# A layer step on 8 cores: loads in a chain, pooling in single steps, output adds on GpSimd, and 16 unused matmuls

### Which function is being tuned?

```python
h = rmsnorm(x, norm_gain) * (1.0 + scale) + shift        # scale, shift, gate from silu(c) @ w_ada
a, ga, u, v, gb, ma, mb = split(h @ w_in)
ya = (pooled(a) - a) @ pool_w + pool_b                    # trailing means over 2, 4, 8, 16 positions, 4 groups
ya = ya * pool_scale * silu(ga)
v  = layernorm(gelu(v)) * ln_g + ln_b
yb = gelu(u) * (tril(sgu_w) @ v + sgu_b) * silu(gb)       # chunks of 128 positions
merged = sigmoid(ma) * (ya @ w_branch_a) + sigmoid(mb) * (yb @ w_branch_b)
x = x + gate * (merged @ w_out)
y = rmsnorm(x, final_gain)
```

### Which lines change?

- Loads of the rows: tile 4 waits for w_a's load (before: for the last shift weights), tile 8 for w_v's, tile 12 for tile 11's.
- 16 matmuls of 512 columns (stage `warm`) into a PSUM bank that nobody reads, after the shift matmuls and before the first a group.
- Pooling is cut into single steps, one after each piece of u, then of gb (one a group) and ga, and VectorE's operations there become `scalar_tensor_tensor` with a factor of 1. The gating of all groups moves from u to gb.
- Output: both halves of the residual add are on GpSimd (before: one on VectorE), the root of a tile comes behind the adds of the next, and a tile waits only for the merged piece with its last column. The mean's 1/D moves into ScalarE's Square.

```diff
-    order += [... ("mod", "shift"), ("E", 0), ("E", "s"), ("W", "v")]
+    order += [... ("mod", "shift"), ("warm", 16), ("E", 0), ("E", "s"), ("W", "v")]
...
+    pool_order = [(g, half) for g in range(4) for half in (1, 0)]
+    steps = [("pool", g, half, i) for g, half in pool_order for i in range(g + 2)]
     for g in range(4):
         for p in range(5):
-            order += [("u", g, p)]
-            if g > 0 and p < 4:
-                order += [("sgu", g - 1, p)]
-            if g > 1 and p == 4:
-                order += [("pool", g - 2, 1), ("pool", g - 2, 0)]
+            order += [("u", g, p)] + steps[:1]
+            steps = steps[1:]
     order += [("W", "ma1"), ("sgu", "s")]
     for g in range(4):
         for p in range(5):
-            order += [("gb", g, p)]
-            if g == 0 and p < 4:
-                order += [("sgu", 3, p)]
-            if g in (1, 2) and p == 0:
-                order += [("pool", g + 1, 1), ("pool", g + 1, 0)]
+            order += ([("sgu", g, p)] if p < 4 else steps[:1]) + [("gb", g, p)]
+            steps = steps[1:] if p == 4 else steps
...
-            order += [("ga", g, p)]
+            order += [("ga", g, p)] + steps[:1]
+            steps = steps[1:]
...
+            elif stage == "warm":
+                bk = bank("warm", "bank", "warm")
+                for i in range(at_[0]):
+                    ins = e.matmul(bk[:, :], ident_b[:, :], slot_of["scale0"][:, i % 8, :], start=True, stop=True)
+                ins.then_inc(s("bank"), up("bank", "warm"))
...
-                pe.wait_ge(s("merged"), at("merged", (7, 4)))
+                pe.wait_ge(s("merged"), at("merged", (7, next(p for p in range(5) if columns(t).stop <= PIECES[p][1]))))
...
+        def add(out, x, y):
+            return e.scalar_tensor_tensor(out, x, 1.0, y, ALU.mult, ALU.add)
...
-                e.tensor_tensor(dst[:, 0:L + 1024 - c0], new, old, ALU.add).then_inc(s("p_step"), up("p_step", (g, half, i)))
+                add(dst[:, 0:L + 1024 - c0], new, old).then_inc(s("p_step"), up("p_step", (g, half, i)))
...
-                e.tensor_tensor(ug[:, g, c0:c0 + 512], ug[:, g, c0:c0 + 512], s_mid[n % 2][:, :, :].rearrange("p i t -> p (i t)"), ALU.mult).then_inc(
-                    s("us"), up("us", (g, b)))
+                e.scalar_tensor_tensor(ug[:, g, c0:c0 + 512], ug[:, g, c0:c0 + 512], 1.0, s_mid[n % 2][:, :, :].rearrange("p i t -> p (i t)"),
+                                       ALU.mult, ALU.mult).then_inc(s("us"), up("us", (g, b)))
...
-                dve.wait_ge(s("gated"), at("gated", (t, 1)))
-                e.tensor_tensor(x_out[t][0:P, 512:D], x_out[t][0:P, 512:D], gt[0:P, :], ALU.add).then_inc(s("x_new1"), up("x_new1", t))
...
-                P, gt = rows[t], gated[(2 * outs.index(t)) % 4]
-                pool.wait_ge(s("gated"), at("gated", (t, 0)))
-                e.tensor_tensor(x_out[t][0:P, 0:512], x_out[t][0:P, 0:512], gt[0:P, :], ALU.add).then_inc(s("x_new0"), up("x_new0", t))
+                P, n = rows[t], outs.index(t)
+                for hh in range(2):
+                    half = slice(hh * 512, (hh + 1) * 512)
+                    pool.wait_ge(s("gated"), at("gated", (t, hh)))
+                    e.tensor_tensor(x_out[t][0:P, half], x_out[t][0:P, half], gated[(2 * n + hh) % 4][0:P, :], ALU.add).then_inc(
+                        s("x_new"), up("x_new", (t, hh)))
+
+            elif stage == "fin":
+                t = at_[0]
                 pool.wait_ge(s("yy"), at("yy", t))
-                root(t, ss2[0:P, t:t + 1], ms2[0:P, t:t + 1], r2[0:P, t:t + 1], "r2", P, 1.0 / D)
+                root(r2[0:rows[t], t:t + 1], ss2[0:rows[t], t:t + 1], "r2", t)
...
-                if t == 4:
-                    sp.wait_ge(s("d_shift1"), 16)
+                if t in (4, 8, 12):
+                    behind = {4: "d_a", 8: "d_v", 12: "d_x11"}[t]
+                    sp.wait_ge(s(behind), 16)
```

More of the change, by code:

```diff
@@ L182, in emit @@
     negh = const("negh", [128, 1], F32)
-    ss, ms, rr, ve, rstd, ss2, ms2, r2 = [const(n, [128, 17], F32) for n in ("ss", "ms", "rr", "ve", "rstd", "ss2", "ms2", "r2")]
+    ss, rr, rstd, ss2, r2 = [const(n, [128, 17], F32) for n in ("ss", "rr", "rstd", "ss2", "r2")]
     mv = const("mv", [128, 17, 2], F32)
@@ L249, in emit @@
     order += [("X", t) for t in (0, 1, 2, 3, SAMPLE)]
-    order += [("T", 0), ("T", "s"), ("mod", "scale"), ("mod", "shift"), ("E", 0), ("E", "s"), ("W", "v")]
+    order += [("T", 0), ("T", "s"), ("mod", "scale"), ("mod", "shift"), ("warm", 16), ("E", 0), ("E", "s"), ("W", "v")]
     order += [("a", 0)] + [("X", t) for t in (4, 5, 6, 7)] + [("T", 1), ("E", 1), ("W", "u"), ("const", "load")]
@@ L448, in pe_program @@
                 pe.wait_ge(s("pooled"), at("pooled", (g, 0)))
+                pe.wait_ge(s("pooled"), at("pooled", (g, 1)))
                 e.matmul(bk[:, 0:c1 - c0], pool_w_bf[:, g, :], apool[:, g, c0:c1], start=True, stop=True).then_inc(
@@ L515, in act_program @@
                     out = xn_s
-                e.activation(out[0:P, :], x_in[t][0:P, :], AF.Square, accum_out=ss[0:P, t:t + 1]).then_inc(s("xx"), up("xx", t))
+                e.activation(out[0:P, :], x_in[t][0:P, :], AF.Square, scale=D ** -0.5, accum_out=ss[0:P, t:t + 1]).then_inc(s("xx"), up("xx", t))
             elif stage == "E" and at_[0] != "s":
@@ L583, in act_program @@
                 P = rows[t]
-                act.wait_ge(s("x_new0"), at("x_new0", t))
-                act.wait_ge(s("x_new1"), at("x_new1", t))
+                act.wait_ge(s("x_new"), at("x_new", (t, 1)))
                 if t != 8:
                     act.wait_ge(s("yy"), at("yy", outs[outs.index(t) - 1]))
-                e.activation(jk[0:P, :], x_out[t][0:P, :], AF.Square, accum_out=ss2[0:P, t:t + 1]).then_inc(s("yy"), up("yy", t))
+                e.activation(jk[0:P, :], x_out[t][0:P, :], AF.Square, scale=D ** -0.5, accum_out=ss2[0:P, t:t + 1]).then_inc(s("yy"), up("yy", t))
     def dve_program(e):
@@ L595, in full, with pool_step @@
             return bank_of[key]
-        def pool_half(g, half):
+        def add(out, x, y):
+            return e.scalar_tensor_tensor(out, x, 1.0, y, ALU.mult, ALU.add)
+        def pool_step(g, half, i):
             w, L = WINDOWS[g], NS + half * 1024
-            steps = g + 1
-            src, n = apool[:, g, :], 0
-            for i in range(steps):
+            base = L - (w - (2 << (i - 1))) if i else 0
+            if i:
+                dve.wait_ge(s("p_step"), at("p_step", (g, half, i - 1)))
+            if i <= g:
                 far = 1 << i
-                c0 = L - (w - 2 * far)
-                dst = pt[i % 2]
+                c0, dst = L - (w - 2 * far), pt[i % 2]
                 if i == 0:
-                    if (g, half) != (0, 1):
-                        dve.wait_ge(s("pooled"), at("pooled", (g, "high") if half == 0 else (g - 1, 0)))
+                    if (g, half) != pool_order[0]:
+                        before = pool_order[pool_order.index((g, half)) - 1]
+                        dve.wait_ge(s("pooled"), at("pooled", before))
                     new, old = apool[:, g, c0:L + 1024], apool[:, g, c0 - 1:L + 1023]
                 else:
-                    dve.wait_ge(s("p_step"), at("p_step", (g, half, i - 1)))
+                    src = pt[(i - 1) % 2]
                     new, old = src[:, c0 - base:L + 1024 - base], src[:, c0 - far - base:L + 1024 - far - base]
-                e.tensor_tensor(dst[:, 0:L + 1024 - c0], new, old, ALU.add).then_inc(s("p_step"), up("p_step", (g, half, i)))
-                src, base = dst, c0
-            dve.wait_ge(s("p_step"), at("p_step", (g, half, steps - 1)))
+                add(dst[:, 0:L + 1024 - c0], new, old).then_inc(s("p_step"), up("p_step", (g, half, i)))
+                return
+            src = pt[g % 2]
             if half == 0:
@@ L619, in pool_half @@
                 dve.wait_ge(s("p_first"), at("p_first", g))
-            e.scalar_tensor_tensor(apool[:, g, L:L + 1024], apool[:, g, L:L + 1024], -float(w), src[:, 0:1024], ALU.mult, ALU.add).then_inc(
-                s("pooled"), up("pooled", (g, "high" if half else "low")))
+            ins = e.scalar_tensor_tensor(apool[:, g, L:L + 1024], apool[:, g, L:L + 1024], -float(w), src[:, 0:1024], ALU.mult, ALU.add)
             if half == 0:
                 dve.wait_ge(s("psum"), at("psum", 0))
-                e.scalar_tensor_tensor(apool[:, g, 0:NS], aT[:, g, 0:NS], 1.0 - w, psumT[:, g, :], ALU.mult, ALU.add).then_inc(
-                    s("pooled"), up("pooled", (g, 0)))
+                ins = e.scalar_tensor_tensor(apool[:, g, 0:NS], aT[:, g, 0:NS], 1.0 - w, psumT[:, g, :], ALU.mult, ALU.add)
+            ins.then_inc(s("pooled"), up("pooled", (g, half)))
         for stage, *at_ in order:
@@ L691, in dve_program @@
                 g_, mean, inv = vg[n % 3][0:P, :], mv[0:P, t, 0:1], rstd[0:P, t:t + 1]
+                dve.wait_ge(s("mv"), at("mv", t))
```

(25 more changed lines are left out.)

### What did one profiled run look like?

One profiled execution on the slowest core, in us unless ns is written; L12 is line 12 of the kernel. 1 busy time (PEld: TensorE's weight loads), 2 busy tenths in 40 slices (PEclk: granted clock), 3 DMA queues, 4 the chain that ended last, 5 costly groups with the idle time before them and its releaser, 6 DMA issues.

```text
span 510.4 us, 7264 instructions; the slowest of 8 cores (506.7 to 510.4 us)
## 1 busy us (share of the span) xinstructions
PE 415.8 (81%) x2402; PEld 223.7 (44%) x2402; DVE 250.8 (49%) x359; ACT 146.3 (29%) x274; POOL 151.1 (30%) x205
## 2 busy tenths in 40 slices
PE   1211686959999949939999999999999998999940
PEld 1211333435466525515555555555555554444420
DVE  1102125654467999993432222222223232799996
ACT  3202563634323413212332222222221211222221
POOL 4200314343240038920012222222421212444442
PEclk9999869889999979978999999999999999999995
DMA  8999999907579006050004200000990002943233
GB/s 200 167 156 212 195 229 200 195 9 90 69 100 167 11 1 84 0 82 1 3 0 57 37 1 0 1 2 1 111 139 0 1 0 39 301 202 123 94 136 148
DMA packets 27990, 45.49 MB, mean 89 GB/s; under 512 B 1464, under 2 KB 21424, under 8 KB 27937
## 3 DMA queue, kind: packets, MB, share of 16 engines
q0 software_dynamic: 19792, 19.92, 29.7%
q1 hardware_dynamic: 8161, 25.10, 15.8%
HBM read 56.13 MB, written 9.27 MB: 128 GB/s over the span
## 4 chain that ended last, share of the span: by engine, by line
PE 63%; DVE 13%; DMA 12%; issue 6%; POOL 3%; ACT 1%; SPq 1%; DVEq 0%; POOLq 0%; ACTq 0%
PE pbk L351 34%; PE pbk L491 12%; DMA w_v<-w_in 10%; PE pbk L462 5%; DVE pt L613 5%; PE pbk L467 5%; PE pbk L402 4%; DMA xins<-xs 2%; DVE s_mid L726 1%; DVE st L685 1%; DVE xlo L785 1%; POOL rr L795 1%; DVE apool L620 1%; POOL rstd L795 1%; DVE gated L777 1%
## 5 line engine op out<-in xcount | busy, mean ns | idle before, releaser
L836 POOL TENSOR_TENSOR mergedT<-sma,smb 128x412 bf16<-128x412 bf16 (+1 forms) x40 | 38.6, 965 | 168.2 <-DVE smb L753 168.2
L750 DVE TENSOR_TENSOR sma<-pbk,sma 128x412 bf16<-128x412 f32 (+1 forms) x40 | 23.5, 588 | 115.5 <-PE pbk L462 115.5
L491 PE MATMUL pbk<-w_out,mergedT 128*128 128x512 bf16 (+1 forms) x272 | 60.8, 387 | 2.2 <-POOL mergedT L836 2.2
L351 PE MATMUL pbk<-hT,w_ma 128*128 128x412 bf16 (+1 forms) x320 | 62.4, 338 | 0.0
L351 PE MATMUL pbk<-hT,w_mb 128*128 128x412 bf16 (+1 forms) x320 | 62.4, 338 | 0.0
L578 ACT ACTIVATE sma<-pbk 128x412 bf16<-128x412 f32 (+1 forms) x40 | 20.6, 515 | 96.2 <-PE pbk L351 96.2
L491 PEld LDWEIGHTS pbk<-w_out,mergedT 128*128 128x128 bf16 (+1 forms) x272 | 26.7, 99 | 36.2 <-issue 5.7
L351 PEld LDWEIGHTS pbk<-hT,w_ma 128*128 128x128 bf16 x320 | 31.0, 98 | 25.5 <-issue 1.2
L351 PEld LDWEIGHTS pbk<-hT,w_mb 128*128 128x128 bf16 x320 | 31.2, 98 | 24.7
L828 POOL TENSOR_TENSOR ug<-ug,sgb 128x412 bf16<-128x412 bf16 (+1 forms) x20 | 28.4, 1446 | 42.7 <-DVE ug L720 41.0
L351 PE MATMUL pbk<-hT,w_a 128*128 128x412 bf16 (+1 forms) x160 | 29.9, 348 | 9.3 <-DMA w_a<-w_in 9.3
(11 more groups left out here) (127 smaller groups left out, 546.1 us busy)
## 6 DMA issues: line engine op xcount, KB each, us to landing
xin<-xp SPq DMA_DIRECT2D x8, 512.0 KB, 9.7
xhi<-xp SPq DMA_DIRECT2D x8, 512.0 KB, 25.7
xlo<-xp SPq DMA_DIRECT2D x8, 512.0 KB, 11.7
yp<-xhi SPq DMA_DIRECT2D x8, 512.0 KB, 2.7
yp<-xlo SPq DMA_DIRECT2D x8, 512.0 KB, 2.6
w_scale<-w_ada POOLq DMA_DIRECT2D x2, 1024.0 KB, 20.1
w_shift<-w_ada POOLq DMA_DIRECT2D x2, 1024.0 KB, 31.4
w_ma<-w_in POOLq DMA_DIRECT2D x2, 1024.0 KB, 17.2
```

Of the source, the lines that this page charges most:

```text
L351: ins = e.matmul(bk[:, 0:c1 - c0], w[:, k, j * 128:(j + 1) * 128], hT[:, k, c0:c1], start=k == 0, stop=k == 7)
L491: ins = e.matmul(bk[0:P, :], mergedT[:, k, columns(t)], slot_of[f"out{hh}"][:, k, :], start=k == 0, stop=k == 7)
L750: e.tensor_tensor(sma[n % 3][:, 0:w], bk[:, 0:w], sma[n % 3][:, 0:w], ALU.mult).then_inc(s("t1"), up("t1", (i, p)))
L836: e.tensor_tensor(mergedT[:, i, c0:c1], sma[n][:, 0:c1 - c0], smb[n][:, 0:c1 - c0], ALU.add).then_inc(s("merged"), up("merged", (i, p)))
```

### How long did it take before?

| what | value |
|---|---|
| median of the runs | 512.04 us (511.33 the lowest) |
| profiled execution, its own time | 512.03 us |
| its span on the slowest core | 510.4 us (the cores: 506.7 to 510.4) |
| busy: TensorE / VectorE / ScalarE / GpSimd | 415.8 / 250.8 / 146.3 / 151.1 us |
| mean granted TensorE clock of that core | 0.943 |
| TensorE's waits for VectorE's xn (normalised rows) | 29.3 us in 12 waits |
| its waits for the loads of w_shift, w_a, w_scale | 11.8, 9.3, 5.6 us |
| its waits in the pooled matmul (L449) and the gating one (L438) | 7.7, 6.4 us |
| granted clock from 60 to 75 us, from 75 to 115 us | 0.56, 0.87 |
| GpSimd's two root instructions of a tile (L793, L795) | 0.19 and 0.55 us |

### What was predicted before the run?

The prediction took the kernel to be bound by different things in its stages: loads at the start, then VectorE, GpSimd and TensorE. It summed 512 - 6 - 1 - 13 - 12 = 480 us and predicted 481 us, range 469 to 494.

### What happened to the run time?

New time over old: 1.0085, so slower.

| | median us | ratio to before, same chip | 95% interval |
|---|---|---|---|
| before | 511.68 | 1 | |
| changed | 516.01 | 1.0085 | 1.0058 to 1.0113 |

The changed kernel is slower by a little under 1%, where 481 us were forecast. One execution in four of each kernel was in a slower state (566.0 and 572.5 us): the medians include it, the ratio leaves it out. The profiled execution has a span of 514.9 us on its slowest core, 510.4 us before.

The account below looks back on a forecast made before the run.

Parts of the forecast that it names:

- The output stage was to give 12 us: Output stage: with both adds on GpSimd, TensorE sets the pace, 17 tiles in 61 us; with the earlier start 12 us less.
- The forecast 3.6 us: Output stage: TensorE's time per tile, from 59.04 us for 264 matmuls, expected to set the pace.
- GpSimd's add slowed by VectorE: Output stage, strongest not-faster case: add takes twice 1.27 us, tile 5.8, stage 99, kernel 511 us; no chance of its own.
- the 8 us behind the last tile: Output stage: about 8 us expected after the last tile, on top of 61 us for 17 tiles.
- the 4.26 us that the prediction counted for VectorE: Output stage before: VectorE's two products of 0.68, add of 1.63 and final product of 1.27 us a tile.
- Loads, 6 us: Start: tiles 8 to 11 wait for w_v instead of sharing DMA engines, so w_v comes some 6 us sooner.
- the counterweight: Start: part of the loads' 6 us can be lost where tiles 4 to 11 come late; no size given.
- Unused matmuls, at most 1 us: Start: 16 matmuls fit the 9.3 us wait for w_a and may lift the first projection group's clock; at most 1 us.
- Pooling and gating, 13 us: 150 to 230 us: single pooling steps and later gating let TensorE run on; 13 of 20 us expected back.

### Why was the prediction wrong?

**The main cause.** 481 us were forecast and 516.0 measured, because the change made the output stage slower by a ring of waits between two engines. In the changed kernel GpSimd does both residual adds of tile t and after them the root of tile t-1; VectorE does the gate products of tile t, then the final product of tile t-1, which needs that root, and only then the gate products of tile t+1, which GpSimd's next adds need. Nothing of tile t+1 on these two engines can begin before the end of this ring, and its parts follow each other: 0.83 us until the first gate product reaches GpSimd, 2.48 for the adds, 0.97 with gaps for the root, and from there 1.30 for the final product and the handing on, 5.58 us in all. Before, VectorE set the pace with 4.13 us a tile. The stage grew from 80.0 to 100.6 us. With VectorE's final product moved one tile later in its program, and no operation added or taken away, the kernel took 497.6 us in place of 516.0 (0.974 of before in place of 1.009); with the order and the adds of the output stage of before it took 493.0 (0.965). That is the loss, shown from two sides.

**The output stage was to give 12 us and cost 20.6.** The step said: GpSimd has 3.3 us a tile, VectorE 2.6, TensorE 3.6, so TensorE sets the pace. Here the prediction failed. In the changed kernel the three sums were right, GpSimd's add even to 0.01 us, but a sum per engine sets the pace only if each engine can work ahead of the others. The diff showed that it can't: the root went behind the adds of the next tile on GpSimd, while VectorE's order kept the final product ahead of the next gate products. This was to be seen by following one tile through both programs. The same step gave nothing for what the engines do to each other once they do run side by side, and with the ring open that alone held the tile at 4.40 us. The forecast 3.6 us did come, as 3.46 us a tile and 68.4 us for the stage, but only with two more changes: the final product one tile later, and its gain read from PSUM.

**GpSimd's add slowed by VectorE was the strongest way to the other side, at 511 us.** The time came out near it by chance, for another reason (and its sum of 99 us for the stage leaves out the 8 us behind the last tile that the main sum counts): in the changed kernel the adds took 1.26 us, undisturbed, because the ring kept them apart from the final product. With the ring open the collision appeared: the pair of adds took 3.48 us in place of 2.48, the final product 2.21 in place of 1.28, and a tile 4.40 us. Both read two operands from SBUF. With the gain in PSUM, so that the product reads one, and the product cut into halves of 512 columns, the adds were back at 2.51 us a pair and the kernel at 485.7 us, 0.946 of before. The halves were not run alone, but VectorE's add in the kernel before has their length and its two inputs in SBUF, and it took 1.63 us beside GpSimd's add against 0.69 without it. So the collision stood in the profile of before as well: of the 4.26 us that the prediction counted for VectorE, 0.94 were this waiting. The Trainium skill, "SBUF — State Buffer", section "SBUF: two separate sides", says that VectorE with two SBUF inputs and GpSimd share one pair of ports, which is locked for a whole instruction while the other blocks. The traces agree: with both engines at it, the product ended 0.93 us late and the adds 1.0 us late, and all three took 3.48 us together, near the 2.48 + 1.28 = 3.76 of one behind the other; with one input in PSUM neither was late.

**Loads, 6 us.** The direction was right and the size was not: the start became 1.9 us shorter (3.0 by the medians of the cores), and with the old load waits the kernel took 2.4 us more (ratios 1.0131 and 1.0085). w_v itself came sooner than forecast, at 57.7 us in place of 67.6, but the v matmuls began only at 65.2 us in place of 67.9. The prediction named the counterweight and gave it too little: holding tile 4 back until w_a has landed at 47.4 us puts the rows of tiles 4 to 7 on the path in the place of w_v.

**Unused matmuls, at most 1 us.** Right in size. Without them the kernel took 514.9 us, the same within the intervals. The group behind them is shorter, 5.76 us for 32 overlapping matmuls (of 0.34 us each) against 8.11 without (of up to 0.55), but what follows waits for the rows either way. The prediction looked for this in the wrong place: the group ran from 50.1 to 57.2 us before, ahead of the stretch from 60 to 75 us whose 0.56 it quoted. In the group's own stretch the granted clock reads 1.00 with and without them, so that row does not explain the difference. Nor are they enough by themselves: with the old load waits w_a came 5.13 us after their end, the clock reads 0.50 from 52 to 56 us, and the group took 7.68 us.

**Pooling and gating, 13 us.** Right. Between the first u matmul and the first output matmul the kernel gained 14.2 us, 2.2 of them from the end of the wait for the last merged piece, which the prediction had put into the output stage. TensorE was idle for 5.4 us there in place of 16.6, and its work took 3.0 us less, at a granted clock of 0.99 in place of 0.97. Its wait of 7.7 us at the matmul of the pooled group is gone; of the 6.4 us that it waited for the sample rows' gating 5.4 are left. A part that the prediction did not name is the same collision as in the output stage: beside GpSimd's products VectorE's pooling steps took 1.7 to 1.9 us before, and in their new places 1.23. How much came from the single steps and how much from the later gating was not run. With the output stage of before, the kernel took 493.0 us, 3.5% less than before; 1.9 us of that lie in the output stage, which now starts without the wait and at a granted clock of 1.00, and the rest ahead of it.

**Why the range missed.** It held every term at its own error and gave no chance to a new wait between engines. The Trainium skill, "Perfetto Trace Analysis", section "Optimization Strategy", asks to look for the gaps of the engine that matters and for the semaphore that ends them. In the changed kernel this leads straight to the ring: in eight of the tiles VectorE's 22.6 us of waiting for the root and GpSimd's 17.1 us of waiting for the gate product name each other.

### What carries over to other kernels?

When work moves from one engine to another, write down both programs for two tiles with their waits, and follow one tile round: if an engine's instruction for the next tile stands behind one that waits for the other engine's last step, the times of both add up, whatever their sums are. The cure took no added operation here: the late step goes one tile later in the program of the engine that must not wait. Then look again at what now runs side by side for the first time, because a ring also keeps apart instructions that disturb each other. And before a duration goes into a sum, look for the same instruction at a moment when the other engine is idle: the time in the profile may hold a wait.

### What did the runs show of the hardware?

- GpSimd's add (128 x 512, float32, two SBUF inputs) and VectorE's `scalar_tensor_tensor` (128 x 1024, two SBUF inputs) exclude each other: 2.48 us a pair and 1.28 alone, 3.48 and 2.21 together. In one tile, the sample rows', the product stood behind both adds, which took 2.48 us; it took 3.43 us, and GpSimd's small root instruction behind the adds 1.05 us in place of 0.19:

```profile
458.14 3.43 DVE L788 SCALAR_TENSOR_TENSOR xouts<-xouts,r,fg_bc 16x1024 f32<-16x1024 f32 x1 [0.99 <-POOL r L798]
...
460.58 1.05 POOL L796 TENSOR_SCALAR r<-ss 128x1 f32<-128x1 f32 x1
```

- VectorE's gate product, with one input in PSUM and one in SBUF, ran beside these adds at its usual 0.68 us.
- In the kernel before, VectorE's own add of 512 columns took 0.69 us in the first output tile, while GpSimd was idle, and 1.63 us in a later one, begun 0.19 us behind GpSimd's:

```profile
436.64 0.69 DVE L779 TENSOR_TENSOR xhi<-xhi,gated 128x512 f32<-128x512 f32 x1
...
452.00 1.27 POOL L842 TENSOR_TENSOR xhi<-xhi,gated 128x512 f32<-128x512 f32 x1
452.19 1.63 DVE L779 TENSOR_TENSOR xhi<-xhi,gated 128x512 f32<-128x512 f32 x1
```

It ended at 453.82, 0.55 us after GpSimd's (453.27). So 0.94 of its 1.63 us were waiting, and GpSimd's add, which had begun first, kept its 1.27.

- The same held for other shapes beside GpSimd's bf16 products of about 412 columns in the middle of the kernel before: VectorE's pooling steps (128 x 1024) took 1.23 us alone and 1.7 to 1.9 beside them, its bf16 products of 512 columns 0.69 and up to 1.37.
